# Encoder layer with product-key experts: other places for weight pieces, the last gate summed later, the first head's rows ahead of the second block's residuals

**Profiler page.** How to read it: one execution, slowest core, us unless ns; L and a number is a source line. 1 busy time by engine, 2 the same in 40 slices (tenths; PEclk the granted TensorE clock), 3 DMA queues, 4 the chain that set the end, 5 groups by cost and what they waited for, 6 DMA issues and landing times.

```text
span 1977.9 us, 12000 instructions
## 1 busy us (share of the span) xinstructions
PE 1402.4 (71%) x4176; PEld 746.9 (38%) x4176; DVE 1299.8 (66%) x1770; ACT 227.4 (11%) x472; POOL 955.2 (48%) x648
## 2 busy tenths in 40 slices
PE   6989998999995679897494662835727448265385
PEld 1558864455461355463242221312313213122132
DVE  5578798625166865655658477587785865957746
ACT  1001230022030120101011010110110101101010
POOL 2111111203006536665757677577675765766741
PEclk9989999999996799898797876968869678687698
DMA  9989799958859999999999999999999999999995
GB/s 375 385 310 363 294 368 352 402 183 309 285 191 415 373 370 407 414 418 411 416 421 421 421 422 421 421 421 421 421 419 421 422 421 419 415 422 421 420 422 222
DMA packets 163595, 754.46 MB, mean 381 GB/s; under 512 B 14112, under 2 KB 24528, under 8 KB 97232
## 3 DMA queue, kind: packets, MB, share of 16 engines
q0 software_dynamic: 99840, 637.57, 78.7%
q1 hardware_dynamic: 57760, 109.06, 15.4%
q10 hardware_dynamic: 5936, 7.07, 1.1%
HBM read 751.56 MB, written 2.10 MB: 381 GB/s over the span
## 4 chain that ended last, share of the span: by engine, by line
PE 47%; DMA 25%; POOL 14%; DVE 8%; issue 4%; ACT 1%; DVEq 0%; ACTq 0%; POOLq 0%
PE ps L1632 27%; POOL arena L551 14%; DMA arena<-in_peer_u_dram,eidx 9%; DMA arena<-in_peer_v_dram,eidx 7%; PE ps L1375 5%; PE ps L1399 5%; PE ps L1383 4%; DMA arena<-in_w_ada_dram 4%; DVE arena L913 3%; DMA arena<-in_w_out_dram 2%; DMA arena<-in_w_in_dram 2%; DMA concatT<-in_w_pq_dram 1%; PE ps L1345 1%; PE ps L1429 1%; DVE arena L1257 1%
## 5 line engine op out<-in xcount | busy, mean ns | idle before, releaser
L1632 PE MATMUL ps<-arena,sm 128*128 128x512 f32 x1488 | 683.4, 621 | 451.5 <-ACT sm L781 425.0
L1257 DVE SCALAR_TENSOR_TENSOR arena<-arena,tokbuf 128x2048 f32<-128x2048 f32 x256 | 585.3, 2292 | 191.7 <-DMA arena<-in_peer_u_dram,eidx 191.6
L551 POOL DMA_INDIRECT arena<-in_peer_u_dram,eidx x256 | 448.1, 1750 | 339.0 <-PE ps L1632 150.8
L1632 PEld LDWEIGHTS ps<-arena,sm 128*128 128x128 f32 x1488 | 293.4, 200 | 839.0 <-ACT sm L781 435.3
L551 POOL DMA_INDIRECT arena<-in_peer_v_dram,eidx x256 | 419.1, 1637 | 240.4 <-PE ps L1632 177.1
L1281 DVE SCALAR_TENSOR_TENSOR lru<-arena,hk,lru 128x2048 f32<-128x2048 f32 x70 | 164.6, 2351 | 212.7 <-DMA arena<-in_peer_v_dram,eidx 212.4
L496 POOL DMA_DIRECT2D arena<-in_w_ada_dram x96 | 69.2, 722 | 388.5 <-DVE arena L913 345.8
L913 DVE SCALAR_TENSOR_TENSOR arena<-arena,sT 128x1024 f32<-128x1024 f32 (+1 forms) x195 | 220.1, 1128 | 40.6 <-DMA arena<-in_w_ada_dram 34.7
L1375 PE MATMUL ps<-arena,uT 128*128 128x512 f32 x512 | 226.2, 601 | 2.9 <-DMA arena<-in_w_in_dram 1.9
L781 ACT ACTIVATE sm<-ident,hk 128x128 f32<-128x128 f32 x186 | 64.1, 393 | 822.0 <-DVE hk L1270 666.5
L1375 PEld LDWEIGHTS ps<-arena,uT 128*128 128x128 f32 x512 | 97.9, 193 | 124.7 <-issue 117.9
(11 more groups left out here) (221 smaller groups left out, 830.7 us busy)
## 6 DMA issues: line engine op xcount, KB each, us to landing
arena<-in_w_ada_dram POOLq DMA_DIRECT2D x96, 1024.0 KB, 10.6
arena<-in_w_in_dram SPq DMA_DIRECT2D x48, 1024.0 KB, 11.0
arena<-in_w_out_dram SPq DMA_DIRECT2D x32, 1024.0 KB, 7.8
lru<-in_w_pq_dram SPq DMA_DIRECT2D x10, 1024.0 KB, 24.5
concatT<-in_w_pq_dram SPq DMA_DIRECT2D x6, 1024.0 KB, 23.6
arena<-in_w_pq_dram SPq DMA_DIRECT2D x4, 1024.0 KB, 5.7
arena<-in_peer_u_dram,eidx POOLq DMA_INDIRECT x256, 14.0
arena<-in_peer_v_dram,eidx POOLq DMA_INDIRECT x256, 14.0
```

Of the source, the lines that this page charges most:

```text
L551: g.indirect_dma_start(out=gathered[:, slot, :], out_offset=None, in_=u_rows if kind == "u" else v_rows, in_offset=bass.IndirectOffsetOnAx ...
L1257: v.scalar_tensor_tensor(out=gathered[:, slot, :], in0=gathered[:, slot, :], scalar=1.0, in1=u2[:, b, :], op0=ALU.mult, op1=ALU.mult, accu ...
L1632: last = t.matmul(y[:, j * 512:(j + 1) * 512], diag[:, n % NDIAG // 4, n % 4, :], gathered[:, slot, j * 512:(j + 1) * 512], start=False, s ...
```

**Old kernel.**

| what | value |
|---|---|
| median of 3 executions | 1977.21 us (1976.56 to 1977.49) |
| the profiled execution | 1979.76 us, span 1977.9 us |
| PE busy | 1402.4 us (71%) |
| DVE busy | 1299.8 us (66%) |
| POOL busy | 955.2 us (48%) |
| moved | 754.46 MB, mean 381 GB/s |

**Computes.**

```python
mod = silu(c) @ w_ada + b_ada                       # sh1, sc1, gt1, sh2, sc2, gt2
u1  = LN(x) * (1 + sc1) + sh1
xl, gl, q, k, v, qi, ki, wi = split(u1 @ w_in)
mix = concat(rglru(xl, gl), sparse_attention(q, k, v, qi, ki, wi)) @ w_out
x   = LN(alpha * x + (1 + gt1) * mix) * ln1_g + ln1_b
u2  = LN(x) * (1 + sc2) + sh2
# peer: 8 heads, for each token and head the 16 best of 128 x 128 experts
s   = (u2 @ w_pq).reshape(256, 8, 2, 128) . sub_keys ; eidx, g = top16 of the sums of two top16
act = gelu(sum_d u_tab[eidx] * u2) ; y = sum_k (g * act)_k * v_tab[eidx_k]
out = LN(alpha * x + (1 + gt2) * y) * ln2_g + ln2_b
```

**Modification.** The weight pieces behind w_in get other places, by a list; two places outside the arena are added (block 1's half of two buffers); the gather slots are used in another order. The last gate's pieces are loaded by SyncE, in the queue of the weights, and the last two gates' sums come after the attention's probabilities, the totals behind it. The scaling of the second half of block 0's transposed rows moves from ScalarE to VectorE. VectorE takes all sixteen rows of the first head ahead of the residuals of block 1. The sum of two pieces of an early pair is moved ahead, and the banks of PSUM that the jobs use are listed for one stretch. The job list is reordered to match; it is left out here.

```diff
@@ row slots, weight pieces and their places
-EARLY_SLOTS = [3, 4, 5, 6, 7]
-SLOT_CYCLE = [4, 5, 6, 7, 3, 0, 1, 2]
+EARLY_SLOTS = [5, 6, 7, 0, 1]
+SLOT_CYCLE = [6, 7, 0, 1, 5, 2, 3, 4]
...
-PIECES += wo_pieces(0, range(4)) + wo_pieces(1, range(1))
-NWIDE = len(PIECES)
-PIECES += head_pieces(0, 0) + head_pieces(0, 1) + wo_pieces(1, range(1, 4))
+KEPT = (NGR + 3, NGR + 4)
+PLACE = [n % RING for n in range(NFRONT)]
+PIECES += wo_pieces(0, range(4))
+PLACE += [0, 1, 2, 0, 1, 2, 0, 1, 2, 3, 4, 5, 6, 7, 0, 1]
+PIECES += wo_pieces(1, range(1))[0:2] + head_pieces(0, 0) + head_pieces(0, 1) + wo_pieces(1, range(1))[2:4]
+PLACE += [2, 3, 4, 5, 6, 7, 0, 1]
+PIECES += wo_pieces(1, range(1, 4))
+PLACE += [KEPT[0], KEPT[1], 2, 3, 4, KEPT[0], KEPT[1], 2, 3, 4, KEPT[0], KEPT[1]]
 NARENA = len(PIECES)
...
-PLACE = [n % RING if n < NFRONT else (n - NWIDE) % RING if NWIDE <= n < NARENA else (n - NFRONT) % NGR if n < NWIDE else NGR + (n - NARENA) % 3
-         for n in range(len(PIECES))]
+PLACE += [NGR + n % 3 for n in range(len(PIECES) - NARENA)]
...
-        late = [concatT[:, NLT:KT, :].rearrange("p n t -> p (n t)"), work[1], work[2]]
+        late = [concatT[:, NLT:KT, :].rearrange("p n t -> p (n t)"), work[1], work[2], u2[:, 1, :], keyscore[:, 1, :]]
@@ SyncE: the last gate's loads in the weight queue
+            def load_last_gate(pieces):
+                for m in pieces:
+                    n = ADA_POS[len(ADA) - 1, m]
+                    await_ada_used(sp_, ADA_FIRST[n])
...
+                    sp_.dma_start(aring[:, ADA_PLACE[n]].rearrange("p (k n) -> p k n", k=nk),
+                                  src.rearrange("(k p) n -> p k n", p=P)).then_inc(last_gate_landed[m % ARING], 16)
...
+                if n == NFRONT:
+                    load_last_gate(range(0, ARING))
+                elif n == NFRONT + RING:
+                    load_last_gate(range(ARING, PAIR_PIECES))
...
+                elif PLACE[n] in KEPT:
+                    await_job(sp_, ("pv", 2))
...
@@ GpSimd
-            for n in range(NADA, len(ADA_PIECES)):
+            for n in range(NADA, len(ADA_PIECES) - PAIR_PIECES):
...
-            await_taken(pool, ("ada", len(ADA) - 3))
+            await_taken(pool, ("ada", 9))
@@ ScalarE
             modulated(0)
-            modulated(1)
             keep_head(0, 0)
@@ VectorE
             ada_sums(2)
+            ada_sums(3, range(0, 2))
             ada_out(2)
             modulate_z(8, 4)
-            ada_sums(3)
+            ada_sums(3, range(2, PAIR_PIECES))
...
-            ada_sums(10)
-            ada_out(9)
             await_taken(dve, ("k", 1))
             rope(T_Q, 2 * NH, HD, RA, 0).then_inc(qk_roped, 1)
-            ada_out(10)
+            ada_out(9)
...
-            ada_sums(11, range(0, 2))
+            ada_sums(10, range(0, 2))
             for u in range(len(UNITS)):
                 probabilities(u)
-            ada_sums(11, range(2, PAIR_PIECES))
-            ada_out(11)
+            ada_sums(10, range(2, PAIR_PIECES))
+            ada_sums(11)
+            ada_out(10)
...
+            def modulated_half():
+                await_job(dve, ("ut", 1))
+                for j in range(8):
+                    k = 8 + j
+                    ins = v.tensor_scalar(uT[:, k, 0:P], bank(("ut", 1))[:, j * P:(j + 1) * P],
+                                          mod[:, SC2 * KT + k:SC2 * KT + k + 1], mod[:, SH2 * KT + k:SH2 * KT + k + 1],
+                                          ALU.mult, ALU.add)
...
             await_taken(dve, ("bc", (GT1, 1)))
-            for cc in range(4):
+            residual(0, 0)
+            ada_out(11)
+            for cc in range(1, 4):
                 residual(0, cc)
             dve.wait_ge(ln1_landed, 32)
             mixed_norms(0)
+            modulated_half()
             await_taken(dve, ("bc", (SH2, 1)))
             modulate_u2(0)
-            residual(1, 0)
             route(0)
             steps.restart()
             route(1)
-            row_dots(0, range(0, 6))
-            residual(1, 1)
-            row_dots(0, range(6, 12))
-            residual(1, 2)
-            row_dots(0, range(12, PK))
+            row_dots(0, range(0, PK))
             close_dots(0)
-            row_dots(1, range(0, 2))
-            residual(1, 3)
-            mixed_norms(1)
+            for cc in range(4):
+                residual(1, cc)
+                row_dots(1, range(cc, cc + 1))
+            first_norm(1)
+            row_dots(1, range(4, 6))
+            second_norm(1)
             v.memset(zeros, 0.0).then_inc(peer_zeros, 1)
-            row_dots(1, range(2, 8))
+            row_dots(1, range(6, 10))
             modulate_u2(1)
-            row_dots(1, range(8, PK))
+            row_dots(1, range(10, PK))
@@ TensorE
+            stream(("k", 0), token_step(uT))
             ada_total(8)
-            stream(("k", 0), token_step(uT))
             stream(("k", 1), token_step(uT))
             ada_total(9)
-            stream(("v", 0), token_step(uT), (0, 1))
-            ada_total(10)
-            stream(("v", 0), token_step(uT), (2, 3))
+            stream(("v", 0), token_step(uT))
...
             stream(("v", 1), token_step(uT))
-            ada_total(11)
...
+            ada_total(10)
             broadcast(GT1)
             pe.wait_ge(lru_done, 1)
             await_taken(pe, ("pv", 2))
-            for c in range(4):
+            stream(("wo", (0, 0)), mix_step(0))
+            ada_total(11)
+            for c in range(1, 4):
                 stream(("wo", (0, c)), mix_step(0))
...
-            stream(("wo", (1, 0)), mix_step(1), (0, 1))
+            stream(("wo", (1, 0)), mix_step(1), (0,))
             turn_z2(0)
-            stream(("wo", (1, 0)), mix_step(1), (2, 3))
+            stream(("wo", (1, 0)), mix_step(1), (1,))
+            await_taken(pe, ("ut", 0))
             await_taken(pe, ("ut", 1))
             stream(("pqh", (0, 0)), head_step(0))
             head_scores(0, 0)
             stream(("pqh", (0, 1)), head_step(0))
             head_scores(0, 1)
+            stream(("wo", (1, 0)), mix_step(1), (2, 3))
             stream(("wo", (1, 1)), mix_step(1))
```

More of the change, by code:

```diff
@@ L169 @@
 JOBS += [("lg", 4, "act"), ("lg", 5, "act"), ("gl", 1, "act")] + [("gate", i, "act") for i in range(4)]
-JOBS += [("ada", 6, "dve"), ("q", 0, "act"), ("ada", 7, "dve"), ("q", 1, "act"), ("ada", 8, "dve"), ("k", 0, "act")]
-JOBS += [("k", 1, "act"), ("ada", 9, "dve"), ("ada", 10, "dve"), ("v", 0, "act")]
+JOBS += [("ada", 6, "dve"), ("q", 0, "act"), ("ada", 7, "dve"), ("q", 1, "act"), ("k", 0, "act"), ("ada", 8, "dve")]
+JOBS += [("k", 1, "act"), ("ada", 9, "dve"), ("v", 0, "act")]
 JOBS += [("qt", 0, "act"), ("qt", 1, "act"), ("kt", 0, "act"), ("kt", 1, "act")]
-JOBS += [("at", 0, "dve"), ("at", 1, "dve"), ("at", 2, "dve"), ("v", 1, "act"), ("ada", 11, "dve")]
+JOBS += [("at", 0, "dve"), ("at", 1, "dve"), ("at", 2, "dve"), ("v", 1, "act")]
 JOBS += [("pt", 0, "act"), ("pt", 1, "act"), ("pv", 0, "act"), ("pt", 2, "act"), ("pv", 1, "act"), ("pv", 2, "act")]
-JOBS += [("bc", (GT1, 0), "act"), ("bc", (GT1, 1), "act"), ("wo", (0, 0), "dve")]
+JOBS += [("ada", 10, "dve"), ("bc", (GT1, 0), "act"), ("bc", (GT1, 1), "act"), ("wo", (0, 0), "dve"), ("ada", 11, "dve")]
 JOBS += [("wo", (0, 1), "dve"), ("wo", (0, 2), "dve"), ("wo", (0, 3), "dve")]
+NSPREAD = len(JOBS)
 JOBS += [("bc", (SC2, 0), "act"), ("bc", (SC2, 1), "act"), ("bc", (SH2, 0), "act"), ("bc", (SH2, 1), "act")]
-JOBS += [("skt", "first", "act"), ("ut", 0, "act"), ("ut", 1, "act"), ("wo", (1, 0), "dve")]
+JOBS += [("skt", "first", "act"), ("ut", 0, "act"), ("ut", 1, "dve")]
 for _h in range(2):
     JOBS += [("pqh", (0, _h), "act"), ("sch", (0, _h), "act")]
-JOBS += [("wo", (1, 1), "dve"), ("wo", (1, 2), "dve"), ("wo", (1, 3), "dve"), ("skt", 0, "act"), ("skt", 1, "act")]
-JOBS += [("ut", 2, "act"), ("ut", 3, "act"), ("pq", 1, "act"), ("sc", 1, "act")]
+SPREAD_PAIR = [0, 1, 2, 0, 1, 2, 0, 1, 2, 0, 1, 3, 2, 0, 1, 2, 3, 0, 1, 2, 3]
+JOBS += [("wo", (1, 0), "dve"), ("wo", (1, 1), "dve"), ("wo", (1, 2), "dve"), ("wo", (1, 3), "dve")]
+JOBS += [("skt", 0, "act"), ("skt", 1, "act"), ("ut", 2, "act"), ("ut", 3, "act"), ("pq", 1, "act"), ("sc", 1, "act")]
 NROTATE = len(JOBS)
@@ L187 @@
 JOBS += [("bc", (GT2, 0), "act"), ("bc", (GT2, 1), "act")]
-JOB_PAIR = [FIXED_PAIR[n] if n < NFIXED else n % NPAIR if n < NROTATE else 2 + (n - NROTATE) % 2 for n in range(len(JOBS))]
+JOB_PAIR = [FIXED_PAIR[n] if n < NFIXED else n % NPAIR if n < NSPREAD else SPREAD_PAIR[n - NSPREAD] if n < NROTATE else 2 + (n - NROTATE) % 2 for n in range(len(JOBS))]
 JOB_AT = {(kind, i): n for n, (kind, i, _) in enumerate(JOBS)}
@@ L345, in scores_of @@
             return sm[:, u, :] if u < 2 else work[1][:, 0:1024]
-        piece_landed = [sem(f"piece_landed{i}") for i in range(NGR + 3)]
+        piece_landed = [sem(f"piece_landed{i}") for i in range(NGR + 5)]
         pieces_used = sem("pieces_used")
         ada_landed = [sem(f"ada_landed{i}") for i in range(NADA)]
```

(29 more changed lines are left out.)

**Outcome.** The kernel needs nearly the same time, 0.25% less.

| | before | after |
|---|---|---|
| median of 20 executions | 1976.83 us | 1971.84 us |
| ratio | | 0.9975, 95% interval 0.9968 to 0.9983 |
| span of the profiled execution | 1977.9 us | 1970.7 us |

The change makes the kernel about 5 us faster, a quarter of a per cent; 14 us were forecast. By the two profiled executions the spans differ by 7.2 us; the one before lies some 3 us above its median.

A forecast was written before the change was run, and what follows sets the result against it. Row transfers were taken to bound the kernel from the first gather on, 512 rows of 1 MB at about 2.5 us; value rows 12 to 16 us earlier gave about 14 us: 1977.2 - 14 = 1963 us, 1952 to 1974 in 8 of 10 cases.

The forecast's parts named there:

- The end moves with the start of the value rows: Row transfers, about 2.5 us each, fill the time from the first gather; the end follows that stream's start and empty time ahead.
- First gather 5 to 8 us earlier: Start of row loading, waiting for the first head's indices at the end of a TensorE chain: 5 to 8 us earlier.
- the first block's w_out may stall 1 to 3 us more: In block 0's output projection on TensorE: an estimated 1 to 3 us more waiting for weight pieces.
- The three places: Buffer places for the first nine pieces of block 0's w_out, named beside its possible stall of 1 to 3 us.
- Scaling shared and one piece less before the head's projection: 3.3 us: After block 0's transposes: one w_out piece instead of two, scaling shared by ScalarE and VectorE; 3.3 us less.
- The second block's rows are transposed some 10 us earlier: Behind the first gather: transposes some 10 us earlier than 678.0, as two w_out transfers leave the contended stretch.
- their 5 us: Five instead of three w_out pieces of the second block held in places ahead: two transfers, 5 us, leave the contended stretch.
- The value rows start 12 to 16 us earlier: Value rows, from 734.1, start 12 to 16 us earlier: the query projection moves with the transposes and meets fewer gathers.
- The strongest way to the other side: Last gate's loads wait for VectorE and hold back w_out; late residuals delay the query projection: 1983 us; slower had chance 0.1.
- the residuals behind all sixteen rows: Second block's residuals, now after all sixteen rows, delay the query projection 10 us more than the earlier gathers give.

**Why the prediction missed.**

The main cause of the measured outcome: two lines near the start, which let VectorE sum two pieces of the fourth shift-and-scale entry (a part of w_ada's columns) while it waits for TensorE's total of the third, bring 10 us, and the rest of the change together loses about half of that again. With only those two lines put back as they were, the changed kernel took 1.0026 of the time before (1.0012 to 1.0041) against 0.9975 with them. The rest of the change starts block 0's output projection w_out earlier and then holds it up: the last gate's loads stand in the weight queue and wait there for VectorE's sums. Behind the first gather it loses more, on the way to the second block's transposes, and wins most of that back in the query projection.

Point by point, by the profiled executions:

- *The end moves with the start of the value rows.* Right, and closer than was said. In eight kernels the value rows started between 712.0 and 736.1 us, and from there to the end it was 1243.8 to 1246.9 us.
- *First gather 5 to 8 us earlier.* It came 11.7 us earlier (586.1 to 574.4), out of two errors that partly cancelled, which was luck. The two lines on the early sums were not looked at. Before, VectorE stood idle for 10.61 us until the third entry's total was there, and TensorE later for 7.29 us until the fourth's sums were:

```profile
100.06 0.23 DVE L928 SCALAR_TENSOR_TENSOR mod<-ps,parT 128x4 f32<-128x4 f32 x2 [10.61 <-PE ps L1345]
127.98 3.55 PE L1345 MATMUL ps<-ones,arena 128*128 128x1 f32 x16 [7.29 <-DVE arena L913]
```

  After, VectorE's wait is 1.94 us and TensorE's 0.35; the pieces' places come free earlier, and in 80 to 160 us the loads move 371 GB/s for 337. The two lines are 10.3 us at the first gather, as the run with them put back shows. And "the first block's w_out may stall 1 to 3 us more" was mis-sized: it took 75.9 us instead of 55.1, 20.8 us more, after a start 29.2 us earlier (459.4 for 488.5). 14.0 us of these are TensorE's two waits for a piece; the rest is the gate's total that now stands inside and slower matmuls behind the waits (16 in 8.59 us, where 16 took 7.03 before). The three places are not the main reason, since with the same places w_out took 62.5 us in a run told below. The reason is the queue: SyncE's loads stand in one order, the last gate's second half among them, and each of those waits until VectorE has summed what lies in its place; VectorE took both gates' sums only behind the attention's probabilities. This is SyncE after the change; the first row is the last four loads of the gate, the second the w_out loads behind them:

```profile
453.82 13.36 SPq L477 DMA_DIRECT2D arena<-in_w_ada_dram  x4
467.22 11.58 SPq L501 DMA_DIRECT2D arena<-in_w_out_dram  x3
```

  With the second last entry (the gate's first half) summed ahead of the rotation again, where VectorE idled, the same four loads went out in 2.30 us from 447.15, w_out took 62.5 us, the first gather came 12.4 us earlier still and the kernel took 0.9906 of the time before. With the last gate's loads left out it was 0.9927.
- *Scaling shared and one piece less before the head's projection: 3.3 us.* Right: from the end of block 0's w_out to the first gather it was 42.5 us, and is 39.1 us.
- *The second block's rows are transposed some 10 us earlier.* This is the step of the prediction that failed. They came 2.4 us later (678.0 to 680.4), although the first gather was 11.7 us earlier: 14.1 us lost behind it. 6.6 us of them are three row products that the change puts between the last residual and the transposes; with them moved behind, the transposes came at 674.0 and the kernel took 0.9955. These lines were in the diff, 2.2 us each in the chain, and were not added up. The other 7.5 us are the last residual, later against the first gather (664.96 - 586.09 = 78.9 us before, 660.84 - 574.43 = 86.4 after). The w_out pieces placed ahead were there (TensorE used ten pieces of the second block before it had to wait for one, instead of seven) but didn't bring their 5 us. Before, VectorE stopped for the third residual:

```profile
649.58 0.69 DVE L1168 TENSOR_TENSOR sm<-ps,lru 128x512 f32<-128x512 f32 x1 [18.18 <-PE ps L1383]
```

  One gather went out at 632.5 and the next only at 654.2, and w_out had more of the transfers in between: from 632 to 650 us it moved 3.33 MB, beside 3.75 MB of gathers. After the change it moved 1.59 MB in that stretch, beside 5.88 MB of gathers. VectorE's new order isn't the reason by itself: with the order of before the third residual's pieces were there in time, so that stop was gone too, w_out again moved 1.59 MB, and the transposes came at 680.0. With w_out wholly ahead of the gathers they came at 676.2, 2.7 us of which were there at the first gather already. So a transfer placed ahead let the gathers run on, and the rest of w_out paid for them.
- *The value rows start 12 to 16 us earlier.* 8.4 us. They would have been 2.3 us later than before, had the query projection not met fewer loads: 45.3 us from the transposes to the value rows instead of 56.0. The direction of that term was said; its size was implied as 2 to 6 us, and it was 10.8.
- *The strongest way to the other side* named two causes and gave 1983 us. One of them happened: the last gate's loads did hold back w_out. The other, the residuals behind all sixteen rows, cost nothing that shows: with them put back between the rows the kernel took 0.9992, no less. The first gather was earlier all the same, for the 10.3 us of the front that the forecast had not seen.

So the forecast's sum, put right by what the two traces show: first gather 11.7 us earlier, 14.1 us lost behind it up to the transposes, 10.8 us gained up to the value rows, 1.2 us lost in the rest, 7.2 us by the spans and 5.0 us by the medians.

The loads of w_out run slowly beside the gathers, and the counts of packets fit two queues that take turns. Between 590 and 632 us after the change the queue page reads (columns: packets, MB, share of 16 engines; q0 is the gathers', q1 the weights'):

```profile
q0 software_dynamic: 1801, 13.05, 75.2%
q1 hardware_dynamic: 2162, 4.30, 26.9%
```

Nearly as many packets of either, but a gather's carry 13.05 MB / 1801 = 7.2 KB and a weight's 4.30 MB / 2162 = 2.0 KB, so w_out gets a quarter of the bytes, and TensorE gets a 1 MB piece every 11.7 us. In 632 to 650 us it was 798 packets of the gathers and 795 of the weights, and with VectorE's order of before 801 and 805. With the gathers held back a piece came every 3.4 us, as fast as TensorE used it. The Trainium skill, "DMA: Bandwidth & Descriptors", section "Queues, rings and completion order", says that each DMA engine goes round its queue rows packet by packet; the counts here agree with that.

What stays open: the share of turns by packets was read from the records and not tried with weight pieces of other row lengths. The places of the weight pieces and the sharing of the scaling were not undone by themselves, so what each brings is not known, and the two early lines were tried only with the rest of the change in place. Why the query projection met so many fewer loads was not tried either.

**What to carry to other kernels.**

Read every line of a diff against the chain of waits from the start, the small reorderings too: here two lines that act between 90 and 130 us brought 10 us, and the rest of the change lost 5. A load put into another engine's queue brings its waits along, and everything behind it in that queue waits as well; before moving one, look when the place that it fills comes free. And where a later part keeps a fixed distance to the end (here 1244 to 1247 us), measure a change by when that part starts, and sum all that newly stands in the chain ahead of it.

**What the runs showed of the hardware.**

VectorE and GpSimd slowed each other. This is the timeline of VectorE after the change, with GpSimd building the diagonals beside it (445.65 to 465 us):

```profile
445.85 2.80 DVE L939 SCALAR_TENSOR_TENSOR arena<-arena,sT 128x1024 f32<-128x1024 f32 x1
448.69 2.27 DVE L937 TENSOR_SCALAR arena<-arena,sT 128x1024 f32<-128x1024 f32 x1
450.99 15.27 DVE L939 SCALAR_TENSOR_TENSOR arena<-arena,sT 128x1024 f32<-128x1024 f32 x7
```

and of GpSimd:

```profile
445.65 9.89 POOL L555 TENSOR_TENSOR uT<-ident,mod 128x1024 f32<-128x1024 f32 x4 [8.07 <-PE ps L1420]
459.61 5.57 POOL L555 TENSOR_TENSOR uT<-ident,mod 128x1024 f32<-128x1024 f32 x2 [4.07 <-PE ps L1620]
```

The same sum takes 1.30 us alone and 2.80 us there; the multiply of L937 0.75 us alone and 2.27 us. The four instructions of GpSimd took 9.89 us here, and 7.45 us in the run with the second last entry summed early, where VectorE made no sums beside them. The sums that the weight queue waits for fell into this stretch, another 6 us or so of it (seven sums in 15.27 us instead of 9.2). The Trainium skill, "SBUF — State Buffer", section "Who interferes with whom", says that a VectorE instruction with two inputs in SBUF, or one in a two-port mode, and a GpSimd instruction that reads SBUF hold one port pair in turn; the trace agrees, with the numbers above.
